# Weight slots released by bank and gate counts in place of TensorE drains

**Profile.** One profiled execution on the slowest core, in us unless ns is written; L12 is line 12 of the kernel. 1 busy time (PEld: TensorE's weight loads), 2 busy tenths in 40 slices (PEclk: granted clock), 3 DMA queues, 4 the chain that ended last, 5 costly groups with the idle time before them and its releaser, 6 DMA issues.

```text
span 1622.2 us, 22777 instructions
## 1 busy us (share of the span) xinstructions
PE 1553.5 (96%) x9097; PEld 1202.2 (74%) x9097; DVE 883.5 (54%) x1567; ACT 631.8 (39%) x1140; POOL 610.5 (38%) x452
## 2 busy tenths in 40 slices
PE   7999999999999899999999989999999999999997
PEld 6887666887887667787767766666787787778776
DVE  4894555137972566437259984478476422332224
ACT  5323656254322456444234225654444222212222
POOL 5464112344544211444425342212254344444441
PEclk9999999999999999999999999999999999999999
DMA  9474001143632101242303221101232232332321
GB/s 346 162 279 156 27 27 54 64 162 111 234 99 85 54 28 51 69 130 96 104 27 104 80 83 53 53 27 53 62 134 78 91 104 81 102 101 81 104 79 77
DMA packets 86217, 158.69 MB, mean 98 GB/s; under 512 B 2736, under 2 KB 20704, under 8 KB 86112
## 3 DMA queue, kind: packets, MB, share of 16 engines
q1 hardware_dynamic: 82256, 148.91, 27.5%
q10 hardware_dynamic: 3856, 8.32, 1.5%
HBM read 155.10 MB, written 2.12 MB: 97 GB/s over the span
## 4 chain that ended last, share of the span: by engine, by line
PE 78%; DVE 13%; issue 3%; ACT 2%; DMA 1%; POOL 1%; PEld 1%; SPq 0%; DVEq 0%; ACTq 0%; PEldq 0%
PE banks L404 10%; PE banks L406 10%; PE banks L405 10%; PE banks L400 8%; PE banks L402 8%; PE banks L401 8%; PE banks L522 4%; PE banks L524 3%; PE banks L523 3%; PE banks L547 2%; PE banks L572 2%; PE banks L562 2%; DVE slots L1904 2%; DVE max L1902 2%; DVE slots L1808 1%
## 5 line engine op out<-in xcount | busy, mean ns | idle before, releaser
L378 POOL TENSOR_TENSOR w_lo<-w_raw,w_hi 128x512 fp32r<-128x512 f32 x440 | 597.0, 1390 | 975.1 <-ACT w_hi L975 975.1
L975 ACT ACTIVATE w_hi<-w_raw 128x2048 fp32r<-128x2048 f32 (+1 forms) x112 | 210.9, 1883 | 213.3 <-DMA w_raw<-w_ff_dram 154.0
L400 PE MATMUL banks<-xh,w_hi 128*128 128x512 f32 x640 | 251.8, 394 | 5.5 <-issue 4.3
L402 PE MATMUL banks<-xh,w_lo 128*128 128x512 f32 x640 | 249.3, 390 | 0.0
L401 PE MATMUL banks<-xl,w_hi 128*128 128x512 f32 x640 | 249.2, 389 | 0.0
L404 PE MATMUL banks<-w_hi,xh 128*128 128x512 f32 x384 | 153.3, 399 | 12.1 <-POOL w_lo L374 9.4
L404 PE MATMUL banks<-w_hi,yh 128*128 128x512 f32 x384 | 152.8, 398 | 8.8 <-issue 3.9
L406 PE MATMUL banks<-w_hi,yl 128*128 128x512 f32 x384 | 151.0, 393 | 0.0
L405 PE MATMUL banks<-w_lo,yh 128*128 128x512 f32 x384 | 150.8, 393 | 0.0
L406 PE MATMUL banks<-w_hi,xl 128*128 128x512 f32 x384 | 150.3, 391 | 0.0
L405 PE MATMUL banks<-w_lo,xh 128*128 128x512 f32 x384 | 150.2, 391 | 0.0
(11 more groups left out here) (335 smaller groups left out, 2508.9 us busy)
## 6 DMA issues: line engine op xcount, KB each, us to landing
w_raw<-w_ff_dram SPq DMA_DIRECT2D x32, 1024.0 KB, 5.2
w_raw<-w_in_dram SPq DMA_DIRECT2D x22, 1024.0 KB, 5.1
work_hi<-w_ada_dram SPq DMA_DIRECT2D x16, 1024.0 KB, 7.1
w_raw<-rec_w_in_dram SPq DMA_DIRECT2D x16, 1024.0 KB, 5.3
w_raw<-att_w_in_dram SPq DMA_DIRECT2D x14, 1024.0 KB, 6.7
work_lo<-w_ada_dram SPq DMA_DIRECT2D x8, 1024.0 KB, 7.6
w_raw<-ple_w_gate_dram SPq DMA_DIRECT2D x8, 1024.0 KB, 5.2
w_raw<-att_w_out_dram SPq DMA_DIRECT2D x4, 1024.0 KB, 5.1
```

The costliest lines, as they stand in the source:

```text
L378: ins = pool.tensor_tensor(wlo[s][:, k, :], raw[s][:, k, :], wh[s][:, k, :].bitcast(F32), ALU.subtract)
L400: pe.matmul(out, w_h, x_h, start=start, stop=False)
L402: return pe.matmul(out, w_l, x_h, start=False, stop=stop)
L975: act.activation(wh[s][:, 0:kn, :], raw[s][:, 0:kn, :], ACT.Copy).then_inc(w_split, 1)
```

**Old kernel.**

- time, median of 3 runs: 1622.12 us (1621.27 to 1622.21)
- the profiled execution: its time, its span: 1623.98 us, 1622.2 us
- TensorE busy (matmuls): 1553.5 us, 96% of the span
- weight loads of TensorE, beside the matmuls: 1202.2 us, 74%
- VectorE, ScalarE, GpSimd busy: 883.5, 631.8, 610.5 us
- granted clock of TensorE, mean: 0.993
- read from HBM: 155.10 MB, 97 GB/s over the span

**Computes.**

```python
def first_block(...):
    for layer in range(2):                      # attention, then recurrence
        u = rms_norm(h, norm_pre[layer])
        y = fox_mixer(u, ...) if layer == 0 else hgrn2_mixer(u, ...)
        h = h + rms_norm(y, norm_post[layer])
        gate = sigmoid(h @ ple_w_gate[layer])
        h = h + (p[layer] @ ple_w_proj[layer]) * gate

def second_block(...):
    h = rmsnorm(x, g_pre_mix) * (1.0 + sc1) + sh1
    proj = h @ w_in                             # q, k, v of both attentions, index, gates
    oa, ob = token_mixers(...)                  # top-256 attention, stick-breaking attention
    merged = sigmoid(gate_a) * (oa @ w_up_a) + sigmoid(gate_b) * (ob @ w_up_b)
    x = x + ga1 * rmsnorm(merged @ w_out, g_post_mix)
    h = rmsnorm(x, g_pre_ffn) * (1.0 + sc2) + sh2
    y = (relu(h @ w_ff1) ** 2) @ w_ff2
    return x + ga2 * rmsnorm(y, g_post_ffn)
```

**Modification.** A table is built ahead of the program: for every chunk, the semaphore and the value that tell that its last matmul is done. It is `w_free` with a running count, or `bank_full` with the number of the chunk's last bank, or the `_full` count of the gate tiles. The load queue waits on the table's entry, and the drains behind groups go. One drain comes in, in place of a bare signal of TensorE after the stage `fq1`.

```diff
--- before.py
+++ after.py
@@ -261,6 +261,75 @@
 
             return 2 if c in [BASE[f"mid{l}"][1] + n for l in range(2) for n in range(2)] else 4
 
+        released, counted = {}, [0]
+
+        def by_count(c):
+            counted[0] += 1
+            released[c] = (w_free, counted[0])
+
+        def by_bank(c, n):
+            released[c] = (bank_full, n + 1)
+
+        def by_group(c, n):
+            by_count(c)
+            by_bank(c + 1, n + 3)
+
+        def by_groups(name, count):
+            for g in range(count):
+                by_group(BASE[name][1] + 2 * g, BASE[name][0] + 4 * g)
+
+        def by_tiles(x):
+            for j in range(4):
+                released[BASE[x][1] + j] = (sg(x + "_full"), 2 * j + 2)
+
+        def by_out_and_ple(l):
+            by_groups(f"outa{l}", 1)
+            by_groups(f"outb{l}", 1)
+            for half in range(2):
+                by_bank(BASE[f"mid{l}"][1] + half, BASE[f"mid{l}"][0] + 8 * half + 3)
+            by_groups(f"pg{l}", 1)
+            by_count(BASE[f"pg{l}"][1] + 2)
+            by_bank(BASE[f"pg{l}"][1] + 3, gate_bank(l, 7))
+
+        def by_values(name):
+            by_count(BASE[name][1])
+            by_bank(BASE[name][1] + 1, BASE[name][0] + TV_V[3])
+
+        by_group(BASE["tv0"][1], BASE["tv0"][0])
+        for name, count in (("v0", 1), ("q0", 2), ("ka0", 1), ("kb0", 1)):
+            by_groups(name, count)
+        by_tiles("g0")
+        by_out_and_ple(0)
+        by_values("tv1")
+        by_groups("v1", 1)
+        by_groups("fq1", 4)
+        by_tiles("g1")
+        by_out_and_ple(1)
+        by_values("tv2")
+        by_groups("qi2", 1)
+        by_count(BASE["vb2"][1])
+        by_bank(BASE["vb2"][1] + 1, BASE["vb2"][0] + 21)
+        for g in range(2):
+            by_group(BASE["qka2"][1] + 2 * g, BASE["qka2"][0] + 8 * g)
+        by_groups("b2", 2)
+        by_tiles("ga2")
+        by_tiles("gb2")
+        for g in range(4):
+            by_bank(BASE["merge2"][1] + g, BASE["merge2"][0] + 4 * g + 3)
+        by_groups("outa2", 1)
+        by_groups("outb2", 1)
+        for ch in range(2):
+            by_bank(BASE["norm3"][1] + ch, BASE["norm3"][0] + 11)
+        n, c = BASE["ffn"][0], BASE["ffn"][1]
+        for i in range(1, 9):
+            if i < 8:
+                by_group(c, n)
+                n, c = n + 4, c + 2
+            for g in range(2):
+                by_bank(c + g, n + 4 * g + 3)
+            n, c = n + 8, c + 2
+        assert sorted(released) == list(range(CHUNKS)), CHUNKS
+
         ctx.enter_context(nc.allow_non_contiguous_dma(reason="small columns of gains"))
         block = ctx.enter_context(nc.Block())
 
@@ -275,7 +344,7 @@
 
                 c = count[0]
                 if c >= SLOTS:
-                    sp.wait_ge(w_free, c - SLOTS + 1)
+                    sp.wait_ge(*released[c - SLOTS])
                 count[0] += 1
                 return c % SLOTS
 
@@ -423,8 +492,6 @@
                                        feature_major, ch == 0 and k == 0, ch == chunks - 1 and k == kn - 1)
                         if ch == chunks - 1:
                             mm.then_inc(bank_full, 1)
-                            if m == 3:
-                                pe.drain().then_inc(w_free, 1)
                         elif m == 3:
                             mm.then_inc(w_free, 1)
                         if between:
@@ -449,8 +516,8 @@
                                            ch == 0 and k == 0, ch == 1 and k == 3)
                             if ch == 1:
                                 mm.then_inc(bank_full, 1)
-                        if half == 1:
-                            pe.drain().then_inc(w_free, 1)
+                            elif half == 1 and m == 3:
+                                mm.then_inc(w_free, 1)
 
             def groups(name, count, kinds, skip=0, **kw):
 
@@ -524,8 +590,6 @@
                 mm = pe.matmul(ps[:, 7, :], w_l, xh[:, k, :], start=False, stop=k == 7)
                 if k == 7:
                     mm.then_inc(sg(x + "_full"), 1)
-                    if tile % 2:
-                        pe.drain().then_inc(w_free, 1)
 
             def all_banks_free(name):
 
@@ -703,7 +766,7 @@
                     mm.then_inc(sg("last_sums"), 1)
 
             groups("fq1", 1, True, skip=3, between=last_sums)
-            pe.sem_inc(bank_full, 1)
+            pe.drain().then_inc(bank_full, 1)
             all_banks_free("outa1")
             pe.sem_inc(sg("rec_full"), 2)
             pe.wait_ge(sg("f_ready"), KT)
@@ -809,8 +872,6 @@
                     if ch == 0 and m == TT - 1:
                         mm.then_inc(w_free, 1)
                 mm.then_inc(bank_full, 1)
-                if m == TT - 1:
-                    pe.drain().then_inc(w_free, 1)
                 pe.wait_ge(sg("ki_ready"), 1)
                 pe.wait_ge(ev_free, BASE["qi2"][2] + 5 + m)
                 for q in range(1, TT):
@@ -941,8 +1002,6 @@
             for m in range(4):
                 half_of(1, m, 0)
                 half_of(1, m, 1).then_inc(bank_full, 1)
-            for ch in range(2):
-                pe.drain().then_inc(w_free, 1)
 
             n, c, _, _ = BASE["ffn"]
             u0 = BASE["norm3"][2]
@@ -1708,7 +1767,7 @@
                 V.mark(dve.scalar_tensor_tensor(out=x_cols[:, k, :], in0=x_cols[:, k, :], scalar=gain0[:, k:k + 1], in1=ps[:, 0, :],
                                                 op0=ALU.mult, op1=ALU.mult))
             V.wait()
-            dve.wait_ge(w_free, 3)
+            dve.wait_ge(*released[2])
             for k in range(4):
                 V.after(dve.tensor_copy(xh[:, k, :], x_cols[:, k, :]))
                 dve.tensor_tensor(xl[:, k, :], x_cols[:, k, :], xh[:, k, :].bitcast(F32), ALU.subtract).then_inc(sg("x_lo"), 1)
```

**Estimate beforehand.** The prediction took TensorE as the bound, busy 1553.5 of 1622.2 us. Pauses 25.5 us, less 4 us off the path, plus 4 us for gate tiles made 25.5 us, of which 25 were kept: 1597 us, range 1590 to 1606 us.

**Effect.** Run time went down by 1.8%.

The changed kernel takes 1593.19 us (median of 4 runs, 1591.65 to 1595.11) beside 1621.94 us before (4 runs). The ratio is 0.9824 with a 95% interval of 0.9807 to 0.9841: 28.75 us less. The profiled execution took 1595.11 us, with a span of 1593.3 us at a mean granted clock of 0.991.

The account below looks back on a forecast made before the run.

Parts of the forecast that it names:

- the pause is the drain's and not the wait's: Feed-forward stage: the 0.26 us issue pause comes from the drain, as a mid-group wait for weights leaves the pitch unbroken.
- The price of a drain: End of a feed-forward group: 1.19 us pass instead of 0.69 us, so each drain costs 0.50 us.
- The count: Pauses removed: 43 ahead of large matmuls and about eight ahead of small ones; 51 x 0.50 = 25.5 us.
- The drains off the path: Four drains beside the choice of the top keys and four around the two gate products gain nothing: 4 us lost.
- The one drain that came in: The drain put in place of a bare signal was claimed to add half a microsecond.
- The drains behind gate tiles: 16 drains among the attention stages, partly covered by other waits: 0.25 us each, 4 us gained.
- what is given back: Gain lost at eight drains, beside the choice of the top keys and around the gate products: 4 us.
- the half microsecond that had been held back: Whole kernel: of the summed gain of 25.5 us the prediction kept 25 us.
- The rival, a lower clock for a TensorE without pauses: Whole kernel: clock falls from 0.993 to 0.97, busy time grows 37 us, giving 1634 us; chance of slower 0.02.
- my reading of the drains behind gate tiles: Expectation before putting those 16 drains back alone: nearly hidden among waits, 0 to 2 us, 1593 to 1595 us.

**Why the prediction was right on the time, and where its terms were off.**

**The main cause.** The time fell because TensorE no longer runs empty behind each group of matmuls (the four banks filled from one or two chunks of weights). With all 81 drains put back, signalling nothing, and the new release of the weight slots kept, the kernel took 1619.72 us beside 1622.33 us for the kernel before; without them it took 1593.19 us. So the earlier release of the slots can have given no more than the 2.6 us between the first two. The stop itself costs, with or without a drain: with TensorE waiting for its own last matmul behind the 23 groups of the feed-forward stage, and no drain there, the kernel took 8.7 us more in its one run, 0.39 us a group. The forecast was 1597 us (1590 to 1606), by this cause.

**That the pause is the drain's and not the wait's** was right. The prediction argued it from the middle of a two-chunk group, where the wait for weights stands without a drain and the pitch of 0.23 us holds. After the change the ends of groups, with their waits, look the same. The Trainium skill, "TensorE: Matmul & The Clock Gate", in "Step-by-step: what each phase is for", says that the emptying of one matmul overlaps the filling of the next, so that only an isolated matmul pays for it. The traces agree: matmuls start 0.23 us apart in a stream, and across a drain 0.49 to 0.54 us are lost in addition. The Trainium skill, on the same page in "Single matmul latency", gives 398 cycles beyond its columns, 166 ns, for a single bf16 matmul at 2.4 GHz; an estimate from that would be 0.17 us a drain. The measured 0.37 to 0.54 us decide, and they are more than twice that.

**The price of a drain** was set at 0.50 us from five rows of one group's end; it is 0.54 us in the feed-forward stage and 0.53 us over all dense stages, since the matmuls after the third are still a little late. About 0.05 us of it went with the signal on the drain: a bare drain in its place costs 0.49 us.

**The count** was mis-sized. The prediction counted 51 pauses from the waits that the trace puts down to issue: 43 ahead of the large matmuls and about eight others. The same list of the kernel before has 15 others outside the recurrent stage, these and six single ones (total us, times, longest us):

```profile
PE banks L468 <- issue: 1.4, 5, 0.4
...
PE banks L652 <- issue: 0.6, 2, 0.4
...
PE banks L772 <- issue: 0.5, 2, 0.3
```

Two of the 15 lie behind gate tiles. Laid side by side the two traces have 57 steps. That is 57 x 0.53 = 30.2 us where 25.5 us stood.

**The drains off the path.** Eight were taken as lost, 4 us. The four ahead of the choice of the top keys were: TensorE came 2.1 us earlier to its wait for VectorE, and the wait grew from 3.6 to 5.8 us. Around the gate products of the two layers steps were given back too, to waits for VectorE and for GpSimd's low parts of the weights and, in the second layer, to the clock (0.57 granted between 748 and 752 us): over the gate products of the second layer TensorE's lead over the kernel before went from 12.0 to 11.8 us, although drains had gone there too. But more than 4 us was given back: 30.2 us from the dense stages and 5.7 us from the gate tiles, less the 28.75 us measured, leave 7.2 us. The profiled executions show 2.1 us of it at the top attention. Two more pieces stand in the recurrent stage. One is a pause of 1.35 us for issue that the kernel before does not have; about 0.8 us of it is saved again at the next waits for VectorE. The other is a stretch at the lower clock, 0.66 granted between 536 and 541 us, which costs about 1.5 us beside two kernels with the same program up to there that ran at 1.00. The rest is spread over waits of half a microsecond to a microsecond and over the clock, and was not taken apart further. The one drain that came in had been set at half a microsecond; no step is seen at it, as TensorE waits for ScalarE right behind it in both kernels, 1.1 us before and 1.3 us after.

**The drains behind gate tiles** (tiles of the gate products, which TensorE fills beside the attention and recurrent stages) were set at 0.25 us each, 4 us. With these 16 alone put back the kernel took 1598.87 us, 5.7 us more. The average hid three different cases: nothing in the attention with forget gates, 0.7 us each in the recurrent stage, where a step of 0.37 us at the drain is followed by further ones ahead of matmuls that wait for VectorE, and a little in the last two attentions. So this term was 1.7 us short in its sum and wrong in its even price. The terms that were too small (count and price 4.7 us, gate tiles 1.7 us) and the one that was too small on the other side (what is given back, 3.2 us) cancel by half; with the half microsecond that had been held back, the forecast gain of 25 us was 3.75 us short. That it came so close is in part luck.

**The rival, a lower clock for a TensorE without pauses,** did not happen. The mean granted clock was 0.993 before and 0.991 after. In the feed-forward stage, where 22 of the 57 pauses went, the row for a whole stretch (length, busy us of each engine with instruction counts, granted clock, DMA share, GB/s) is, before and then after:

```profile
1320.00:1620.00 300.00, 288.90 (x1250) 232.70 (x1248) 93.70 (x145) 66.98 (x69) 122.75 (x98) 1.00 0.27 90
```

```profile
1300.00:1590.00 290.00, 284.62 (x1256) 235.44 (x1254) 93.51 (x145) 67.02 (x69) 124.08 (x99) 1.00 0.29 93
```

The clock is 1.00 in both, and 290 us now hold six more matmuls than 300 us did.

**What to carry to other kernels.**

In this kernel, where the matrix engine is the bound, a drain behind a group cost about half a microsecond, though only half of that showed as idle time. Count what it lets go by the last matmul's own signal, and let the consumer wait on that count, even if it needs a table of one semaphore and value per buffer. Price such a pause from starts, over several matmuls past it, not from the idle time alone: 0.26 us were shown as idle and 0.54 us were lost. Then ask which stages another engine ends, since the time won ahead of them can turn into a longer wait: here 2.1 us ahead of the top attention did.

**What the runs showed of the hardware that was not expected.**

- Four ways of stopping TensorE in a stream of matmuls 0.23 us apart had four prices: a drain that signals at a group's end 0.54 us, a bare one there 0.49 us, a wait for its own last signal there 0.39 us, and a bare drain in the middle of a bank 0.37 us.
- Stretches at the lower clock, 1.2 GHz for 2.4 GHz, follow waits of TensorE, last some 3 to 7 us each in these two traces, and do not stand at the same places in every execution. Before the change one stood at the start of the attention with forget gates, with a granted clock of 0.57 between 156 and 160 us, behind waits of 0.3 and 0.5 us; after it that place ran at full clock, and one stood in the recurrent stage, with 0.66 between 536 and 541 us, behind waits of 0.8 and 0.5 us. A difference of one or two microseconds at a single place in two traces can be nothing but that: it helped to mislead my reading of the drains behind gate tiles.
- The four runs of the changed kernel differ by 3.5 us, and their times rise as their mean clock falls: 1591.65 us at 0.994, 1592.42 at 0.993, 1593.96 at 0.992, 1595.11 at 0.991.
- With drains taken out, TensorE stopped where it had not stopped before. In the recurrent stage of the changed kernel a row of 32 small matmuls breaks after the 18th, with no wait for a semaphore in between (TensorE's timeline):

```profile
524.76 0.38 PE L788 MATMUL banks<-slots 128*32 128x32 f32 x18
526.48 0.33 PE L788 MATMUL banks<-slots 128*32 128x32 f32 x14 [1.35 <-issue]
```

  With drains in the middle of banks, or with waits for its own last bank, in the feed-forward stage alone, TensorE breaks after the same matmul, for 1.51 us. In the kernel before, and with all drains or only those behind gate tiles put back, the row runs through. Two packets of the instruction queue, 16 KB each, moved between 523 and 529 us in the changed kernel, so TensorE may have waited for its instructions; no run here tests it.
